# Values between the two latent key products, rotated queries behind the first scores, and PE's feed-forward quarters written out

### What is the reference?

```python
c_kv = rmsnorm(proj[..., OFF_MLA_CKV:OFF_MLA_KR], mla_kv_norm_g[l])
q_b = jnp.einsum('bsr,rf->bsf', c_q, w_uq[l]).reshape(B, S, MLA_HEADS, MLA_QK_DIM)
q_nope = q_b[..., :MLA_NOPE_DIM]
q_rope = rope(q_b[..., MLA_NOPE_DIM:], positions)
kv_b = jnp.einsum('bsr,rf->bsf', c_kv, w_ukv[l]).reshape(B, S, MLA_HEADS, MLA_NOPE_DIM + MLA_V_DIM)
k_nope = kv_b[..., :MLA_NOPE_DIM]
v_b = kv_b[..., MLA_NOPE_DIM:]
o_b = mla_attention(q_nope, q_rope, k_nope, k_rope, v_b)
...
u = jax.nn.relu(jnp.einsum('bsd,df->bsf', h, w_ff1[l]))
x = x + g2 * jnp.einsum('bsf,fd->bsd', u * u, w_ff2[l])
```

### What does the change do?

PE's three looped quarters of each feed-forward become three calls in a row. In the latent stage the second half's values come between the two key products, and the first key product waits for one read-out fewer. The rotated queries are turned after the first late score, into banks 6 and 7 instead of 0 to 3. Both copies of the turned queries, and that of the rotated ones behind the first exponentials, are on ACT.

```diff
 ACT:
-                    for v in range(2):
+                    for v in (1, 0):
 ...
             heads_out(3, qn[:, 0:4, :].rearrange("p h s -> p (h s)"), 6, 2)
-            heads_out(5, qr[:].rearrange("p h s -> p (h s)"), 0, 2)
-            attention(LATE_JOBS, len(NSA_JOBS), SCALE.get)
+            heads_out(4, qn[:, 4:8, :].rearrange("p h s -> p (h s)"), 4, 2)
+            attention(LATE_JOBS, len(NSA_JOBS), SCALE.get,
+                      lambda: heads_out(5, qr[:].rearrange("p h s -> p (h s)"), 6, 2))
 DVE:
             rotate_queries(1)
-            dve.wait_ge(heads_turned, 4)
-            nc.vector.tensor_copy(qn[:, 4:8, :].rearrange("p h s -> p (h s)"),
-                                  ps[:, 4:6, :].rearrange("p b n -> p (b n)")).then_inc(queries_copied, 1)
             attention(LATE_JOBS, len(NSA_JOBS))
 PE:
                 quarter(norms, between if modulated else None)
-                per = {lower_ready: 64, "groups": 8, hidden_ready: 4}
-                if modulated:
-                    per["mods"] = KC
-                with loop(pe, c, QUARTERS - 1, per):
+                for _ in range(QUARTERS - 1):
                     quarter(None, between if modulated else None)
 ...
-            pe.wait_ge(evacuated, c.at("groups"))
+            pe.wait_ge(evacuated, c.at("groups", -1))
             pe.wait_ge(heads_copied, 2)
 ...
             keys(halves[0]).then_inc(kv_done, 1)
+            values(halves[1], 6).then_inc(kv_done, 1)
+            pe.wait_ge(evacuated, c.at("groups"))
             values(halves[0], 4).then_inc(step_used, 1)
-            values(halves[1], 6).then_inc(kv_done, 1)
             c.next("groups")
             pe.wait_ge(evacuated, c.at("groups"))
             keys(halves[1]).then_inc(step_used, 1)
 ...
+            pe.wait_ge(v_stored, 1)
+            turn_queries(0, 6)
             pe.wait_ge(v_stored, 2)
-            turn_queries(0, 6)
             turn_queries(4, 4)
+
+            def turn_rotated():
+                pe.wait_ge(heads_copied, 3)
+                pe.wait_ge(roped, T)
+                for j in range(MLA_HEADS // 2):
+                    for t in range(T):
+                        o = S * (j % 2) + t * P
+                        op = nc.tensor.transpose(ps[:, 6 + j // 2, o:o + P],
+                                                 qrope[:, t, 2 * j:2 * j + 2, :].rearrange("p h d -> p (h d)"), ident[:])
+                op.then_inc(heads_turned, 1)
+
+            def queries_stored():
+                pe.wait_ge(heads_copied, 5)
+
             pe.wait_ge(evacuated, c.at("groups"))
-            pe.wait_ge(roped, T)
-            for j in range(MLA_HEADS // 2):
-                for t in range(T):
-                    o = S * (j % 2) + t * P
-                    op = nc.tensor.transpose(ps[:, j // 2, o:o + P],
-                                             qrope[:, t, 2 * j:2 * j + 2, :].rearrange("p h d -> p (h d)"), ident[:])
-            op.then_inc(heads_turned, 1)
-            pe.wait_ge(heads_copied, 4)
-            pe.wait_ge(queries_copied, 1)
-            attention(LATE_JOBS, len(NSA_JOBS))
+            attention(LATE_JOBS, len(NSA_JOBS), turn_rotated, queries_stored)
```

More of the change, by code:

```diff
@@ L236, in program @@
         v_stored = sem("v_stored")
-        pads_ready, krope_ready, kv_done, queries_copied = sem("pads_ready"), sem("krope_ready"), sem("kv_done"), sem("queries_copied")
+        pads_ready, krope_ready, kv_done = sem("pads_ready"), sem("krope_ready"), sem("kv_done")
         roped, heads_turned, heads_copied = sem("roped"), sem("heads_turned"), sem("heads_copied")
```

### Where does the old version spend its time?

How to read it: one execution, slowest core, us unless ns; L and a number is a source line. 1 busy time by engine, 2 the same in 40 slices (tenths; PEclk the granted TensorE clock), 3 DMA queues, 4 the chain that set the end, 5 groups by cost and what they waited for, 6 DMA issues and landing times.

```text
span 2272.7 us, 29448 instructions
## 1 busy us (share of the span) xinstructions
PE 2202.8 (97%) x11458; PEld 1883.6 (83%) x11458; DVE 1512.4 (67%) x1456; ACT 1012.2 (45%) x1262; POOL 15.1 (1%) x40
## 2 busy tenths in 40 slices
PE   7999999999999999999999898999999999999997
PEld 6888888788888888888878697887888888888886
DVE  6676566777777677767778865557555555655655
ACT  5443364544344344344355544545444443443442
POOL 1000000000000000000000000000000000000000
PEclk9999999999999999999999999999999999999999
DMA  8775508777887877877867353355556656556553
GB/s 323 292 277 180 168 1 315 245 274 287 285 276 280 300 253 265 299 270 279 303 231 279 121 192 112 125 191 151 183 204 182 192 201 186 186 188 200 184 196 120
DMA packets 213106, 499.67 MB, mean 220 GB/s; under 512 B 10068, under 2 KB 12680, under 8 KB 199800
## 3 DMA queue, kind: packets, MB, share of 16 engines
q1 hardware_dynamic: 211528, 491.16, 63.3%
q0 software_dynamic: 1456, 6.72, 0.8%
HBM read 495.68 MB, written 2.17 MB: 219 GB/s over the span
## 4 chain that ended last, share of the span: by engine, by line
PE 60%; issue 36%; DVE 2%; ACT 1%; DMA 0%; SPq 0%; POOL 0%; DVEq 0%; ACTq 0%; POOLq 0%
PE ps L1530 17%; PE ps L1519 9%; PE ps L1520 9%; PE ps L1521 9%; PE ps L1535 9%; PE ps L1711 2%; PE ps L1767 1%; PE ps L1577 1%; PE ps L1630 1%; PE ps L1594 0%; PE ps L1717 0%; ACT prob L707 0%; PE ps L1768 0%; PE ps L1765 0%; DMA raw<-in_nsa_w_in_dram 0%
## 5 line engine op out<-in xcount | busy, mean ns | idle before, releaser
L912 DVE TENSOR_TENSOR lower<-raw,upper 128x1024 fp32r<-128x1024 f32 (+2 forms) x733 | 884.0, 1216 | 523.7 <-ACT upper L498 520.4
L498 ACT ACTIVATE upper<-raw 128x1024 fp32r<-128x1024 f32 (+2 forms) x733 | 769.0, 1054 | 951.8 <-PE ps L1521 529.2
L1530 PE MATMUL ps<-xs,upper 128*128 128x512 f32 x2688 | 676.1, 394 | 4.6 <-DVE h L1002 4.2
L1530 PEld LDWEIGHTS ps<-xs,upper 128*128 128x128 f32 x2688 | 484.7, 189 | 92.6 <-issue 5.0
L1519 PE MATMUL ps<-upper,hidden 128*128 128x512 f32 x1024 | 399.4, 390 | 0.0
L1520 PE MATMUL ps<-lower,hidden 128*128 128x512 f32 x1024 | 398.7, 389 | 0.0
L1521 PE MATMUL ps<-upper,hidden 128*128 128x512 f32 x1024 | 398.7, 389 | 0.0
L1535 PEld LDWEIGHTS ps<-xs,lower 128*128 128x128 f32 x2688 | 367.7, 191 | 26.3
L1535 PE MATMUL ps<-xs,lower 128*128 128x256 f32 x2688 | 375.7, 283 | 0.0
L1519 PEld LDWEIGHTS ps<-upper,hidden 128*128 128x128 f32 x1024 | 192.3, 188 | 40.3 <-DVE lower L912 0.9
L1521 PEld LDWEIGHTS ps<-upper,hidden 128*128 128x128 f32 x1024 | 192.3, 188 | 39.9
(11 more groups left out here) (260 smaller groups left out, 1165.7 us busy)
## 6 DMA issues: line engine op xcount, KB each, us to landing
raw<-in_ffn_w_dram SPq DMA_DIRECT2D x128, 1024.0 KB, 5.8
raw<-in_w_ff_dram SPq DMA_DIRECT2D x128, 1024.0 KB, 5.4
modraw<-in_w_mod_dram SPq DMA_DIRECT2D x96, 1024.0 KB, 7.5
raw<-in_nsa_w_in_dram SPq DMA_DIRECT2D x40, 1024.0 KB, 5.2
raw<-in_nsa_w_out_dram SPq DMA_DIRECT2D x16, 1024.0 KB, 7.1
raw<-in_ple_w_gate_dram SPq DMA_DIRECT2D x16, 1024.0 KB, 5.2
raw<-in_w_out_dram SPq DMA_DIRECT2D x16, 1024.0 KB, 5.1
raw<-in_w_in_dram SPq DMA_DIRECT2D x12, 1024.0 KB, 5.3
```

Source lines behind the costliest of these rows:

```text
L498: nc.scalar.activation(dst, src, ACT.Copy).then_inc(upper_ready, 1)
L912: nc.vector.tensor_tensor(low, src, up, ALU.subtract).then_inc(lower_ready, 1)
L1530: mm(ps[:, 4 * par + f, :], up[:, kk, f * P:(f + 1) * P], both, start=(k == 0), stop=False, skip_group_check=True)
```

### How long did it take before?

| what | value |
|---|---|
| median of 3 runs | 2275.6 us (2274.2 to 2277.11) |
| profiled execution: time, span | 2274.36 us, 2272.7 us |
| PE busy | 2202.8 us, 97% of the span |
| weight loads (PEld) | 1883.6 us, 83% |
| DVE busy | 1512.4 us, 67% |
| ACT busy | 1012.2 us, 45% |
| DMA | mean 220 GB/s |

### Faster or slower?

New time over old: 0.9927, so faster.

| what | before | after |
|---|---|---|
| median | 2274.93 us (4 runs, 2274.2 to 2277.11) | 2260.36 us (4 runs, 2259.7 to 2261.08) |
| ratio | 1 | 0.9927, 95% interval 0.9915 to 0.994 |
| profiled execution: time, span | 2274.36 us, 2272.7 us | 2260.09 us, 2258.2 us |

The kernel is 14.6 us faster. The lines of the kernel after are two lower on PE, so that L1530 is now L1528 and L1711 is L1709.

What follows compares the result with a forecast made beforehand. TensorE (PE), busy for 97% of the span, was taken to bound the kernel, so only its gaps counted. 2275.6 - 6 (feed-forward) - 7 (latent stage) = 2262.6 us; predicted 2262.5 us, range 2257 to 2270.

Steps and rivals of the forecast that it cites:

- The feed-forward term: First feed-forward's loop back edges: written out, gaps of 1.97 and 2.24 us and slower products, laid to the jump, go; about 6 us.
- The latent term: Latent stage: first score needs only the second key sum and starts at about 1389.1 instead of 1394.99 us; 5.9 us.
- The reserve for the clock: First late scores: up to 3 us beyond the 5.9 if PE's clock, 0.77 after the gaps, stays full; 7 counted together.
- The way to the other side: Straight code makes PE wait for instructions, scores stay tied to DVE's rotations: some 5 us lost, 2280 us; chance of slower 0.03.

### Why was the prediction right?

The main cause of the 14.6 us is PE standing still less at two places, in parts that add: the back edges of the first feed-forward's loop, 6.4 us in the traces and 6.0 us with that loop alone written out, and the latent stage, 7.7 us in the traces and 7.2 us with that stage alone changed. PE was busy for 97% of the span, and the change takes its gain from gaps like these. 2262.5 us was forecast, 2260.36 us measured; the terms were 6 and 7 us.

**The feed-forward term held, and its reason only in part.** The prediction took the gaps of 1.97 and 2.24 us, and slower products behind them, for the sequencer's jump, and didn't believe the releaser that the rows named, DVE's read-out of the last group. Its sum for them, some 6.5 us put down as 6, compares durations (2.94, 1.86 and 2.10 us) with distances from start to start (1.84 and 0.95); beside the durations of the same products in the kernel after (1.98 and 1.12) it is 6.0. The releaser was indeed wrong: with the same read-out at the same place and no jump the gap is gone. But it isn't the jump as such. The loop of the second feed-forward jumps too, and in the kernel before no gap stands behind its edges. The size held because it was read from the gaps and not from their cause.

PE's instructions come in pieces while the kernel runs; the page of before and the page of after count them on the instruction queue (packets, MB):

```profile
q8 instruction: 96, 1.57, 0.3%
```

```profile
q8 instruction: 86, 1.41, 0.3%
```

That is 16 KB to a piece, and the written-out kernel needs ten fewer though it runs the same products and only 405 of 29448 instructions fewer: it looks as if each jump throws away what was got ahead and gets the head anew. With the first feed-forward alone written out it is 90, so two jumps cost some six pieces there and four in the second. In straight code a piece is got every 20 to 32 us, and no gap shows.

At a back edge it counts when the piece lands. The queue's view of a tenth of a microsecond gives the pieces that start in it and the time they took, as a share of 16 engines; here before, from 793.7 us, at the first loop's edge, and from 1903.0 us, at the second's:

```profile
q8 instruction: 1, 0.02, 58.3%
```

```profile
q8 instruction: 1, 0.02, 78.3%
```

The first took 0.93 us and landed at 794.7, while the last product of the trip begins at 794.11; PE goes on at 796.47, 1.8 us behind the landing. The other took 1.25 us and landed at 1904.3, ahead of the last product at 1905.75; the next follows at 1905.97 without a gap, 1.7 us behind the landing. It is the same at all 18 back edges of loops in five of the traces: the next product starts 1.6 to 1.9 us behind the landing of the last piece before it. So PE stands where that piece lands late.

Two things were seen to move the landing. With the modulation weights' transfers cut, so that the traffic fell from about 280 to 193 GB/s, the piece started 2.2 and 2.5 us ahead of the trip's last product instead of 0.4 and 0.0, and the gap at the jump went; 1.23 and 1.37 us after the fourteenth product were left, where PE went on 1.3 us behind the landing of the next piece. With 64 more PE instructions ahead of the loop on top of that, these went too, and a quarter took 178.5 us, as written out 178.4. But that move opened gaps of 0.75 and 0.92 us at the edges of the second feed-forward's loop, under unchanged traffic: two pieces now started there within 0.6 us, and the second took 2.05 and 2.27 us. So the place of a loop alone can open a gap at the jump, and close the pause that light traffic had left (in the one run of that kernel); whether it would have closed the gaps of the first loop under full traffic wasn't run.

**The latent term held, step by step.** It was forecast that the first score, freed of the rotation and of the copy of the rotated queries, would start 5.9 us sooner and wait only for the second key sum. Counted from the last query product it starts 6.2 us sooner, and its one wait is 0.70 us for that sum. With the turn of the rotated queries put back in front of the scores, PE stood 3.17 us behind DVE's rotation again and the stage lost 4.9 us in the trace, 5.4 us in time. With the old order of keys and values the 1.32 us behind the last query copy came back and the stage lost 1.6 us. These two make 6.5 of 7.7 us; in the rest lies the wait of 1.11 us for the copy of the rotated queries, which wasn't put back by itself, nor was the second query copy on DVE.

**The reserve for the clock was half needed.** Up to 3 us were allowed if PE's clock stayed full in the first scores, and 1.1 us counted. The granted clock did go from 0.77 to 1.00 there, and 1.5 us came of the scores behind the start: the first sixteen products took 3.42 us before (1394.99 to 1398.41) and 1.89 after (1381.96 to 1383.85). The turns of the rotated queries, now among the scores, cost nothing there: from their start to the next product it is 0.87 us, and the wait for the exponentials fell by as much, from 2.06 to 1.19 us. The reserve wasn't too large for every run, though. With the first feed-forward alone written out and the latent stage as before, the clock in the first seven microseconds of scores was 0.57, and the stage took 3.0 us longer than in the profile of before; in the three profiles with the whole new stage, or with it but for the old order of keys and values, it was 1.00. So 1.5 us is this pair of profiles, and not a fixed price.

**The way to the other side didn't open.** Straight code that starves for instructions, with scores still tied to DVE's rotations, was put at 2280 us. With one piece each 20 to 32 us it has no gap at any quarter's end, and the first score starts ahead of the rotated queries' turns.

### What carries over to other kernels?

A gap at a loop's back edge is read against the same loop elsewhere and against the loop's entry before any releaser is believed. If the instruction queue shows extra pieces, writing the body out took the gap away here; moving the loop by a few dozen instructions took it away in one loop and opened one in another. Work that an engine must wait for (here a rotation on another engine) belongs behind the first work that doesn't need it, best where the engine waits anyway: the turns cost nothing there, and put back in front they and their wait cost 5 us. The wait's price is the gap plus the slower clock behind it.

### What did the runs show that was not expected?

- The placement of a loop counts: 64 instructions ahead of it, with the traffic light, moved the cost of a back edge in the first feed-forward from 1.6 and 1.7 to 0.1 and 0.2 us, and put 0.75 and 0.92 us of gap on the edges in the second, which had none.
- Stages that no edit touched differ by about 2 us from one profile to the next, by PE's clock as work resumes. In the ten microseconds behind the gate stage's first wait the granted clock was 0.83 before and 1.00 after, worth 1.6 us (the first twelve products and the turns behind them took 4.8 us before, 1175.28 to 1180.05, and 3.2 after, 1170.67 to 1173.84):

```profile
1175.00:1185.00 10.00, 9.72 (x40) 7.83 (x41) 8.75 (x15) 8.37 (x15) 0.00 (x0) 0.83 0.53 171
```

```profile
1170.40:1180.40 10.00, 9.73 (x49) 8.11 (x50) 9.78 (x16) 8.59 (x15) 0.00 (x0) 1.00 0.53 163
```

  At the kernel's start it went the other way, where the first eight products took 2.09 us before and 3.36 after; by the first modulation sum the kernel after was 1.8 us behind. So a part of 1 or 2 us is sized between two near marks in the traces, and not from the difference of two times.
